# Five raw weight places, a longer warm-up, an earlier key norm and the history columns at the end

## The diff under test

Raw weight pieces get five places instead of three; the two new ones lie on memory that the ring and the token rows use later, and the loads that reuse this memory wait for them. All pieces are then loaded, and split by ScalarE and VectorE, without other work between the last ones. The warm-up ahead of the first product grows from 12 to 21 matmuls. The own sum of squares is taken after the sixth piece instead of the fourth, and the own columns are normed in one go. On ScalarE and VectorE the second tile's token norm moves behind the first tile's key norm. The two history columns of the new tokens move from the middle of the own columns to their end, so that all but the C and h projections, and the output, work on 138 columns instead of 140; VectorE puts them back in order when it multiplies C by h.

```diff
-YC = OC - HALO
-S0 = P + HALO
+YC = P + QS
+UC = P + HALO + QS
+OC = HALO + UC
+S0 = P
-WARM = 12
+WARM = 21
+RAWS = RAW + 2
...
+        w_raw_3 = early("w_raw_3", [P, KVF], F32)
...
+        w_raw_4 = region(xt_at)[0]("w_raw_4", [P, KVF], F32)
+        w_raws = [w_raw[:, n, :] for n in range(RAW)] + [w_raw_3[:, :], w_raw_4[:, :]]
...
             def load_w(k):
-                if k >= RAW:
-                    sp.wait_ge(w_low_made, k - RAW + 1)
-                sp.dma_start(w_raw[:, k % RAW, :], w_kvf[:, k, :]).then_inc(raw_loaded[k % RAW], 16)
+                if k >= RAWS:
+                    sp.wait_ge(w_low_made, k - RAWS + 1)
+                sp.dma_start(w_raws[k % RAWS], w_kvf[:, k, :]).then_inc(raw_loaded[k % RAWS], 16)
...
             load_w(3)
+            load_w(4)
             sp.dma_start(xo[:, :, :], x_own).then_inc(xo_loaded, 16)
-            load_w(4)
+            load_w(5)
+            load_w(6)
+            load_w(7)
+            load_xt(0)
             sp.dma_start(squares_f[:, :], squares).then_inc(consts_loaded, 16)
             sp.dma_start(masks_f[:, :], masks).then_inc(consts_loaded, 16)
-            load_w(5)
-            load_xt(0)
-            load_w(6)
-            load_w(7)
             load_block(0)
+            load_block(1)
             load_x(2)
             load_xt(1)
-            load_block(1)
+            load_block(2)
+            load_block(3)
             load_xt(2)
             sp.dma_start(lf[:, NEW + 1:NB, :], cached_lf).then_inc(cache_lf_loaded, 16)
-            load_block(2)
-            load_block(3)
...
             act.activation(own_sq, xo[:, :, :], ACT.Square).then_inc(own_squared, 1)
-            w_high(4)
-            w_high(5)
+            for k in range(5, KD):
+                w_high(k)
...
             tok(0)
-            for k in range(6, KD):
-                w_high(k)
-            tok(1)
             square_a(0)
             square_b(0)
             x_high(2)
             k_root(0)
             take_vf(0)
+            tok(1)
...
-                    dve.tensor_tensor(u_sb[:, :], got, c_sb[:, :], ALU.mult).then_inc(block_taken, 1)
+                    for to, c0, n in ((0, 0, HALO + P), (HALO + P, HALO + YC, HALO), (UC - QS + HALO, HALO + P, QS)):
+                        ins = dve.tensor_tensor(u_sb[:, to:to + n], got[:, c0:c0 + n], c_sb[:, c0:c0 + n], ALU.mult)
+                    ins.then_inc(block_taken, 1)
...
                 if kind == "B":
-                    dve.tensor_tensor(z[:, j, :], got, y_cv[:, :], ALU.mult).then_inc(block_taken, 1)
+                    dve.tensor_tensor(z[:, j, 0:P], got[:, 0:P], y_cv[:, 0:P], ALU.mult)
+                    dve.tensor_tensor(z[:, j, S0:YC], got[:, S0:YC], y_cv[:, UC - QS:UC], ALU.mult).then_inc(block_taken, 1)
...
-            for k in range(4, 6):
+            for k in range(4, KD):
                 w_lower(k)
             dve.wait_ge(own_rooted, 1)
             link(dve.reciprocal(r_own[:, :], r_own[:, :]))
-            own_norm(0, 3)
-            w_lower(6)
-            own_norm(3, KD)
-            w_lower(7)
+            own_norm()
             tok(0)
-            tok(1)
...
             k_norm(0)
+            tok(1)
...
-                if k == 3:
+                if k == 5:
 
                     pe.wait_ge(own_folded, 3)
                     pe.matmul(ps[:, 6, 0:OC], ones_f[:, :], own_sq[:, 0, :], start=True, stop=True).then_inc(own_summed, 1)
```

More of the change, by code:

```diff
@@ L41 @@
 HALO = 2
-OC = HALO + P + HALO + QS
-YC = OC - HALO
-S0 = P + HALO
+YC = P + QS
+UC = P + HALO + QS
+OC = HALO + UC
+S0 = P
 KVF = 2 * AD + NH
@@ L151, in build @@
         u_sb = conv("u_sb", [P, OC], F32)
-        y_cv = conv("y_cv", [P, YC], F32)
+        y_cv = conv("y_cv", [P, UC], F32)
         a_sq = region(conv_at, spot[0])[0]("a_sq", [P, CJ, YC], F32)
@@ L175, in build @@
         ring = put("ring", [P, SLOTS - RAW, KD * P], F32)
-        early, _ = region(ring_at + KD * P * 4, spot[0])
+        early, _ = region(ring_at, spot[0])
+        w_raw_3 = early("w_raw_3", [P, KVF], F32)
         xr1 = early("xr1", [P, KD * P], F32)
@@ L187, in build @@
         xr0 = put("xr0", [P, KD * P], F32)
+        xt_at = spot[0]
         xt = put("xt", [P, DM], F32)
+        w_raw_4 = region(xt_at)[0]("w_raw_4", [P, KVF], F32)
+        w_raws = [w_raw[:, n, :] for n in range(RAW)] + [w_raw_3[:, :], w_raw_4[:, :]]
         k_out = k_sq
@@ L228, in build @@
         xo_loaded = sem("xo_loaded")
-        raw_loaded = [sem(f"raw_loaded_{i}") for i in range(RAW)]
+        raw_loaded = [sem(f"raw_loaded_{i}") for i in range(RAWS)]
         block_loaded = [sem(f"block_loaded_{i}") for i in range(SLOTS)]
@@ L362, in own_cols @@
         def own_cols(kind):
-            return slice(0, OC) if kind in "Ch" else slice(HALO, OC)
+            return slice(0, OC) if kind in "Ch" else slice(HALO, HALO + YC)
         def score_bank(i):
@@ L405, in load_xt @@
                     sp.wait_ge(x_squared, p)
+                else:
+                    sp.wait_ge(w_low_made, RAWS)
                 sp.dma_start(xt[:, :], x_rows[t * P:(t + 1) * P, :]).then_inc(xt_loaded, 16)
             def load_w(k):
-                if k >= RAW:
-                    sp.wait_ge(w_low_made, k - RAW + 1)
-                sp.dma_start(w_raw[:, k % RAW, :], w_kvf[:, k, :]).then_inc(raw_loaded[k % RAW], 16)
+                if k >= RAWS:
+                    sp.wait_ge(w_low_made, k - RAWS + 1)
+                sp.dma_start(w_raws[k % RAWS], w_kvf[:, k, :]).then_inc(raw_loaded[k % RAWS], 16)
             def load_block(b):
@@ L418, in load_block @@
                     sp.wait_ge(w_low_made, KD)
+                elif i == RAW:
+                    sp.wait_ge(w_low_made, RAW + 1)
                 elif i == RAW + 1:
+                    sp.wait_ge(w_low_made, RAW + 1)
                     sp.wait_ge(x_low_made, 2)
@@ L482, in _ @@
             load_block(NOWN + 3)
-            sp.dma_start(y_out[:, :, :], x_own[:, :, HALO:OC]).then_inc(residual_loaded, 16)
+            sp.dma_start(y_out[:, :, :], x_own[:, :, HALO:HALO + YC]).then_inc(residual_loaded, 16)
             sp.wait_ge(u_kept, 2 * CJ)
@@ L516, in w_high @@
             def w_high(k, c0=0, c1=KVF):
-                act.wait_ge(raw_loaded[k % RAW], 16 * (k // RAW + 1))
-                act.activation(w_hi[:, k, c0:c1], w_raw[:, k % RAW, c0:c1], ACT.Copy, scale=gx[:, k:k + 1]).then_inc(
+                act.wait_ge(raw_loaded[k % RAWS], 16 * (k // RAWS + 1))
+                act.activation(w_hi[:, k, c0:c1], w_raws[k % RAWS][:, c0:c1], ACT.Copy, scale=gx[:, k:k + 1]).then_inc(
                     w_high_made if c1 == KVF else w_first_high, 1)
@@ L590, in _ @@
             w_high(3)
+            w_high(4)
             act.wait_ge(xo_loaded, 16)
             act.activation(own_sq, xo[:, :, :], ACT.Square).then_inc(own_squared, 1)
-            w_high(4)
-            w_high(5)
+            for k in range(5, KD):
+                w_high(k)
             act.wait_ge(own_summed, 1)
@@ L790, in w_lower @@
                 dve.wait_ge(high, n)
-                dve.scalar_tensor_tensor(out=w_lo[:, k, c0:c1], in0=w_raw[:, k % RAW, c0:c1], scalar=gx[:, k:k + 1],
+                dve.scalar_tensor_tensor(out=w_lo[:, k, c0:c1], in0=w_raws[k % RAWS][:, c0:c1], scalar=gx[:, k:k + 1],
                                          in1=w_hi[:, k, c0:c1].bitcast(F32), op0=ALU.mult, op1=ALU.subtract).then_inc(low, 1)
@@ L854, in take_block, with own_norm @@
                     dve.tensor_copy(u_last[:, j, 2:4], u_sb[:, OC - HALO:OC]).then_inc(u_kept, 1)
-                    link(dve.tensor_scalar(y_cv[:, :], u_sb[:, 0:YC], tap[:, j, 0:1], None, ALU.mult))
+                    link(dve.tensor_scalar(y_cv[:, :], u_sb[:, 0:UC], tap[:, j, 0:1], None, ALU.mult))
                     for n in (1, 2):
-                        link(dve.scalar_tensor_tensor(out=y_cv[:, :], in0=u_sb[:, n:n + YC], scalar=tap[:, j, n:n + 1],
+                        link(dve.scalar_tensor_tensor(out=y_cv[:, :], in0=u_sb[:, n:n + UC], scalar=tap[:, j, n:n + 1],
                                                       in1=y_cv[:, :], op0=ALU.mult, op1=ALU.add))
                 if kind == "B":
-                    dve.tensor_tensor(z[:, j, :], got, y_cv[:, :], ALU.mult).then_inc(block_taken, 1)
+                    dve.tensor_tensor(z[:, j, 0:P], got[:, 0:P], y_cv[:, 0:P], ALU.mult)
+                    dve.tensor_tensor(z[:, j, S0:YC], got[:, S0:YC], y_cv[:, UC - QS:UC], ALU.mult).then_inc(block_taken, 1)
                     dve.wait_ge(block_taken, b + 1)
-            def own_norm(k0, k1):
-                for k in range(k0, k1):
+            def own_norm():
+                for k in range(KD):
                     ins = dve.scalar_tensor_tensor(out=ho[:, k, :], in0=xo[:, k, :], scalar=gx[:, k:k + 1], in1=r_own[:, :],
                                                    op0=ALU.mult, op1=ALU.mult)
-                if k1 == KD:
-                    ins.then_inc(own_normed, 1)
```

(7 more changed lines are left out.)

## The computation

```python
h = rmsnorm(x, norm_g)
q, k, v, g_a, f_pre, cb, cc, ch, g_c = jnp.split(h @ w_in, SPLIT_POINTS, axis=-1)
q = rmsnorm(q.reshape(b, n, N_HEADS, HEAD_DIM), q_g)
k = rmsnorm(k.reshape(b, n, N_HEADS, HEAD_DIM), k_g)
logf = jax.nn.log_sigmoid((f_pre + b_f).astype(jnp.float32))
c = jnp.cumsum(logf, axis=1)
att = fox_attention(q, k, v, c, c, ...)      # softmax(q.k/sqrt(d) + c_t - c_s), causal, times v
u = cc * ch
u_pad = jnp.concatenate([conv_past, u], axis=1)
z = cb * sum(conv_w[i] * u_pad[:, i:i + n] for i in range(CONV_W))
mix = jnp.concatenate([rmsnorm(att, att_g) * jax.nn.silu(g_a),
                       rmsnorm(z, conv_g) * jax.nn.silu(g_c)], axis=-1)
out = x + mix @ w_out
```

## Where the time went without the edit

| | us |
|---|---|
| three timed runs | 214.95, 234.81, 235.06 (median 234.81) |
| the profiled execution's own time | 215.44 |
| its span, slowest core (core 3) | 213.7 |
| spans of the eight cores | 209.8 to 213.7 |
| TensorE (PE) busy | 202.9, 95% of the span |
| VectorE (DVE) busy | 114.1, 53% |
| ScalarE (ACT) busy | 88.7, 42% |

### Profiler output for the unedited kernel

One profiled execution on the slowest core, in us unless ns is written; L12 is line 12 of the kernel. 1 busy time (PEld: TensorE's weight loads), 2 busy tenths in 40 slices (PEclk: granted clock), 3 DMA queues, 4 the chain that ended last, 5 costly groups with the idle time before them and its releaser, 6 DMA issues.

```text
span 213.7 us, 3803 instructions; the slowest of 8 cores (209.8 to 213.7 us)
## 1 busy us (share of the span) xinstructions
PE 202.9 (95%) x1533; PEld 192.2 (90%) x1533; DVE 114.1 (53%) x263; ACT 88.7 (42%) x168; POOL 13.7 (6%) x28
## 2 busy tenths in 40 slices
PE   8199899999999999999999999999999899999994
PEld 8099899999999999999999999999967678889993
DVE  0184482834725323696624630176947789775342
ACT  2374534664623344430436232751257445433410
POOL 3000600000000000000000002003000000001033
PEclk9859999999999999999999999999999999999999
DMA  5979895599997445053452231993999300110003
GB/s 84 275 240 301 276 277 206 173 297 324 282 352 305 142 153 199 0 199 125 169 196 101 98 98 15 250 337 139 298 325 293 135 5 0 55 46 0 3 0 107
DMA packets 12721, 36.76 MB, mean 172 GB/s; under 512 B 1696, under 2 KB 3872, under 8 KB 12576
## 3 DMA queue, kind: packets, MB, share of 16 engines
q1 hardware_dynamic: 12704, 36.52, 52.6%
HBM read 35.14 MB, written 1.37 MB: 171 GB/s over the span
## 4 chain that ended last, share of the span: by engine, by line
PE 81%; DMA 11%; DVE 3%; ACT 2%; SPq 1%; issue 0%; POOLq 0%
PE ps L1159 22%; DMA w_raw<-in_w_kvf 11%; PE ps L1118 11%; PE ps L1119 11%; PE ps L1120 11%; PE ps L1365 7%; PE ps L1350 4%; PE ps L1313 4%; PE ps L1297 2%; DVE w_lo L791 2%; PE ps L1299 2%; PE ps L1298 2%; ACT w_hi L518 2%; PE ps L1149 2%; PE ps L1247 1%; PE ps L1262 1%
## 5 line engine op out<-in xcount | busy, mean ns | idle before, releaser
L1118 PE MATMUL ps<-w_hi,xh 128*128 128x320 f32 (+1 forms) x192 | 64.3, 335 | 5.0 <-DVE xh L786 4.7
L1119 PE MATMUL ps<-w_lo,xh 128*128 128x320 f32 (+1 forms) x192 | 62.2, 324 | 0.0
L1120 PE MATMUL ps<-w_hi,xh 128*128 128x320 f32 (+1 forms) x192 | 62.1, 323 | 0.0
L1118 PEld LDWEIGHTS ps<-w_hi,xh 128*128 128x128 f32 x192 | 36.8, 192 | 5.9 <-issue 4.9
L1120 PEld LDWEIGHTS ps<-w_hi,xh 128*128 128x128 f32 x192 | 36.8, 192 | 0.0
L1119 PEld LDWEIGHTS ps<-w_lo,xh 128*128 128x128 f32 x192 | 36.8, 192 | 0.0
L1159 PE MATMUL ps<-ho,ring 128*128 128x140 f32 (+1 forms) x240 | 30.7, 282 | 0.0
L1159 PEld LDWEIGHTS ps<-ho,ring 128*128 128x128 f32 x240 | 30.0, 189 | 0.0
L791 DVE SCALAR_TENSOR_TENSOR w_lo<-w_raw,small_f,w_hi 128x1032 fp32r<-128x1032 f32 (+2 forms) x9 | 10.6, 1183 | 15.8 <-ACT w_hi L518 15.7
L1159 PE MATMUL ps<-ho,w_raw 128*128 128x140 f32 (+1 forms) x144 | 18.6, 282 | 0.0
L1159 PEld LDWEIGHTS ps<-ho,w_raw 128*128 128x128 f32 x144 | 18.1, 189 | 0.0
(11 more groups left out here) (181 smaller groups left out, 258.2 us busy)
## 6 DMA issues: line engine op xcount, KB each, us to landing
ring<-in_w_blocks SPq DMA_DIRECT2D x20, 512.0 KB, 6.6
w_raw<-in_w_blocks SPq DMA_DIRECT2D x12, 512.0 KB, 6.0
w_raw<-in_w_kvf SPq DMA_DIRECT2D x8, 516.0 KB, 7.7
xt<-in_x_rows SPq DMA_DIRECT2D x8, 512.0 KB, 6.1
xr<-in_x_tiles SPq DMA_DIRECT2D x6, 512.0 KB, 5.8
ckt<-in_cached_kt SPq DMA_DIRECT2D x2, 1024.0 KB, 10.1
cv<-in_cached_v SPq DMA_DIRECT2D x1, 2048.0 KB, 11.9
xr<-in_x_tiles SPq DMA_DIRECT2D x2, 384.0 KB, 9.0
```

The lines of the kernel that those rows point to most:

```text
L1118: pe.matmul(out, a_hi, b_hi_, start=first, stop=False)
L1119: pe.matmul(out, a_hi, b_lo_, start=False, stop=False)
L1120: return pe.matmul(out, a_lo, b_hi_, start=False, stop=last)
```

## Timing with the edit

Change in run time: -0.47%.

The changed kernel took 214.17 us (median of 13 executions, 212.48 to 214.91), the kernel before 215.98 (214.51 to 235.61, 13 executions). Six executions of the kernel before fell into a slower state (234 to 236 us) and are left out of the ratio; the median of the other seven is 214.95. The ratio is 0.9953, 95% interval 0.9932 to 0.9975: 1.0 us faster, where 3.4 were forecast.

What follows compares the result with a forecast made beforehand. TensorE's nearly unbroken first part was taken to bound the kernel, held back by clock and waits. Terms gave 0.8 + 2.3 + 0.7 = 3.8 us, or 2.2; 3.4 off 215.0 gave 211.6 us, range 209.6 to 214.0.

Steps and rivals of the forecast that it cites:

- waits for pieces and for the folded squares: First part, 24.20 to 34.40 us: TensorE loses 0.8 us, 0.7 to folded squares, rest to raw pieces; all gone.
- the clock during the first products: Products from 10.60 to 15.20 us at 1.2 GHz: full clock saves 2.3 us, about 0.7 if it falls again.
- narrower columns: Blocks of 16 records without history columns take 1.91 instead of 1.94 us; with the output projection, 0.7 us.
- beside the path: New order of first key norm and five small VectorE operations more per channel group: off the path, no cost counted.
- the second sum: Whole kernel: 2.2 us gained if the clock falls once more during the first products.
- The larger sum: Whole kernel: 0.8 + 2.3 + 0.7 = 3.8 us gained if the clock holds; the case leaned to.
- The risk that was named: From 40 to 60 us TensorE, 3 us early, waits for own-column blocks and tiles in full queues; ending at 214.8 us.

Runs made afterwards that it cites:

- padded kernel: Changed kernel plus 24 one-column VectorE memsets on a tile nothing reads: 219.41 us on one chip; 221.87 us, 0.9925 of the kernel before, on a second.

## Review

### Why the prediction was wrong

The forecast was 211.6 us with a range of 209.6 to 214.0. It had two sums: 3.8 us (0.8 from waits for pieces and for the folded squares, 2.3 from the clock during the first products, 0.7 from narrower columns), and 2.2 us if the clock falls once more during these products. It leaned to the first and took 3.4. The kernel took 214.17 us, 1.0 us (ratio 0.9953) less than the one before. The direction was right; the size was off by 2.4 us, in two places: by the spans 1.0 us was lost at the end, and at the start 1.5 us were won where 2.7 were counted on.

**The main cause: VectorE's added operations were put beside the path, and cost 1.0 us at its end.** The prediction said that the small VectorE operations which put the history columns back in order (it counted five more per channel group; the diff adds three) lie beside the path. As work they do. But they make VectorE's program longer (274 instructions instead of 263), and after the change one more piece of instructions (0.01 MB) arrives in the last two microseconds, while SyncE waits for the last y store. That store then lands after 2.8 instead of 1.8 us, on every core. On another chip, where these kernels took 219 to 221 us, and with 24 idle VectorE operations more in the middle of the program, the piece came 16 us before the end and SyncE's last wait was 1.4 us instead of 2.3; on four cores of one die the spans fell by 1.0 us (211.94 against 212.93) although the program had become longer still, and the whole time by 0.7 (219.41 against 220.09). With 24 more waits on SyncE, and with 12 or 30 warm-up products on TensorE instead of 21, the late piece stayed. The store's 138 columns were the same in all of them. The two come together on every core profiled: in the six executions without the added operations the piece comes after VectorE's last operation and the span ends 3.3 to 3.5 us after that operation; in the four with them it ends 2.3 to 2.8 us after it.

The packets of the traces show a part of how one delays the other. In the six executions, on all 48 cores, the piece starts 1.4 to 1.5 us after the last store's issue, and the store's last packet, of 4 bytes, starts only as the piece ends, 1.7 to 2.5 us after the issue; in the kernel before it starts after at most 1.4. Why the store then counts as landed up to 1.0 us after this packet, instead of some 0.4, isn't shown. The padded kernel's tiles also lie 96 bytes further on, which wasn't parted from its longer program.

**The second cause: the clock was taken to hold, and it fell once more on the slowest core.** There it reads 0.50 from 11.6 to 15.1 us, where before it did from 8.5 to 15.4. From the first product to the first own-column block this core took 25.16 us instead of 26.72: 1.6 us less, where a clock that holds was to give 3.1 with the waits, and one that falls again 1.5 (0.8 of waits and 0.7 of clock). That the second sum fits so well is in part luck, as TensorE's idle time fell by 0.4 us there and its busy time by 1.2. With 0.7 us for the columns this sum is 2.2; less the 1.0 at the end it gives the 1.2 by which the span shrank. It isn't one execution alone: in 12 of the 13 timed ones the slowest core has a mean clock of 0.992 or less; in the profiled one only the two cores whose clock fell are that low.

The larger sum was too large by itself. The six cores whose clock held took 24.8 us for the stage, against 26.1 in the mean of the kernel before: 1.3 us less, not 3.1. Their busy time fell by 2.0 us, near the 2.3, but their idle time rose from 0.4 to 1.1, where 0.8 was to go: a TensorE at full speed is ahead of the pieces, and nearly all of this idle time (0.6 to 1.5 us a core) is spent waiting for low parts. On core 1, whose clock held, the second raw piece is 7.6 us on the way, then ScalarE takes 1.17 and VectorE 1.30 us, and its products start at 12.8 us, 0.7 us after TensorE has run dry. In the kernel before, where the clock fell ahead of the first products or during them on every core, four of the eight cores were idle for no more than 0.1 us of the stage. What the clock alone is worth to the slowest core isn't settled: its first product starts at 10.74 us, 1.6 later than the cores' mean, and its first own-column block 1.9 later. Thirty warm-up products in place of 21 kept the clock from falling to the half on every core of three executions; on one chip the stage became 0.8 us shorter and started 0.9 later, and the time stayed within 0.3 us; on a second chip the time was 0.7 us shorter.

**The waits, and the places.** That the own sum of squares no longer holds up TensorE was right: its 0.7 us are gone. In the kernel before, this wait stood on three of the eight cores alone (0.7, 0.6 and 0.2 us), the slowest one among them. The rest of that term was put on the raw places, with little weight, and the runs show no gain from them in the stage: with three places again it takes 25.65 us against 25.71 on one chip and 26.62 against 26.46 on another. On the second chip the time with three places was 1.1 us longer than the late store accounts for, on the die that was held back most, and why stays open. The first three pieces have places of their own either way. The longer warm-up does shorten the stage: with 12 products again it takes 27.24 us, with 21 it takes 26.46.

**The columns.** Right: 0.03 us a block (1.88 instead of 1.91 with 138 columns instead of 140), 0.73 us from the first own-column block to the end of TensorE's work.

**The risk that was named,** a TensorE that is early and then waits for blocks between 40 and 60 us, did not come: it is busy 20.00 of 20 us there.

What stays open is what the cure of both costs is worth where the clock stays up after the first products. With 24 more VectorE operations and 30 warm-up products together the ratio was 0.9943 (0.9920 to 0.9966), no better within its interval than the changed kernel's 0.9953, on a chip whose cores were all granted 0.81 for 9 to 15 us. So the 1.0 us at the end is shown in the traces and in the spans of one die, and not yet in the time of a kernel whose clock stays up.

### What to carry to other kernels

Before a clock is priced at full speed, look at what feeds the engine: a stage at the half clock hides waits, and here 2.0 us of busy time won where the clock held became 1.3 us of a shorter stage, as TensorE then waited for its pieces. An operation that is off the critical path still lengthens its engine's program; when a kernel gets slower at its very end, compare the pieces of instructions in the last microseconds and the landing of the last store. With eight cores the time is the slowest one's, so an average wait counts for less than the core whose first transfers land last.

### What the hardware showed

The granted clock rose or fell between two levels in the traces compared (0.50 and 1.00, that is 1.2 and 2.4 GHz): it fell 2.6 us after the last warm-up product on core 3 of the kernel before, and in the changed kernel two of eight cores fell about 1 us into their products, after 3.0 and 2.1 us without work, while the other six, without work for at most 1.8 us, did not. The gap alone doesn't settle it: with three places on another chip one core fell after 1.6 us without work and another, after 1.8, did not. Of the two levels the Trainium skill says the same (TensorE: Matmul & The Clock Gate, "Part 1: The HAM clock gate").

On the three chips of the experiments a third value, 0.81, came mostly 5 to 17 us into the dense products, at about the same time on neighbouring cores (0 and 1, 2 and 3, and so on), and ended after 6 to 17 us, in one execution later, while TensorE was still fully busy. The same section of the Trainium skill tells of a limiter at 13/16 once three cores of a die run dense matmuls, for the whole die and as long as the load lasts. The value agrees; that it came by pairs of cores and went under full load does not.

Eleven more instructions on VectorE cost 1.0 us at the end of a kernel of 212 us, and 24 idle ones more took it away again: without these a piece of 8,192 bytes of instructions came 1.8 to 2.0 us before the end of the span on all 48 cores profiled, with them about 16 us before it on all 32.
